# A decoder layer on one core: the product for dt turned round, the decay sums one block later, and VectorE and TensorE reordered around the output projection

**Profiler page.** One profiled execution on the slowest core, in us unless ns is written; L12 is line 12 of the kernel. 1 busy time (PEld: TensorE's weight loads), 2 busy tenths in 40 slices (PEclk: granted clock), 3 DMA queues, 4 the chain that ended last, 5 costly groups with the idle time before them and its releaser, 6 DMA issues.

```text
span 1159.4 us, 13609 instructions
## 1 busy us (share of the span) xinstructions
PE 1080.4 (93%) x5496; PEld 544.5 (47%) x5496; DVE 352.6 (30%) x554; ACT 202.5 (17%) x290; POOL 55.2 (5%) x61
## 2 busy tenths in 40 slices
PE   8999998999999989898989898989898989898986
PEld 7999987634434333433343333333333333333432
DVE  5988885313212121212121212121212121211212
ACT  5646454301010000000000000001000101010102
POOL 1001056100000000000000000000000000000000
PEclk8999999799999999999999999999999999999999
DMA  9755589679999999999999999999999999999994
GB/s 272 276 182 167 179 324 347 252 274 370 429 428 426 428 427 431 427 428 431 427 428 429 427 431 427 429 430 427 429 428 427 431 427 429 429 427 429 428 418 177
DMA packets 60065, 441.50 MB, mean 381 GB/s; under 512 B 6528, under 2 KB 29180, under 8 KB 35132
## 3 DMA queue, kind: packets, MB, share of 16 engines
q1 hardware_dynamic: 57980, 436.87, 91.5%
q0 software_dynamic: 464, 3.69, 0.8%
q10 hardware_dynamic: 1584, 0.43, 0.2%
HBM read 439.90 MB, written 1.06 MB: 380 GB/s over the span
## 4 chain that ended last, share of the span: by engine, by line
PE 61%; DMA 34%; DVE 1%; ACT 1%; issue 1%; POOL 1%; SPq 1%; ACTq 0%; DVEq 0%; POOLq 0%
PE ps L1654 35%; DMA ring<-in_w_gate_up 34%; PE ps L1639 6%; PE ps L1414 4%; PE ps L1415 4%; PE ps L1420 4%; PE ps L1732 2%; PE ps L1554 1%; PE ps L1558 1%; PE ps L1555 1%; PE ps L1511 1%; PE ps L1770 1%; PE ps L1726 1%; ACT whi L744 1%; POOL wlo L636 0%
## 5 line engine op out<-in xcount | busy, mean ns | idle before, releaser
L1654 PE MATMUL ps<-ring,work 128*64 128x512 f32 x3040 | 693.7, 608 | 59.0 <-DMA ring<-in_w_gate_up 54.8
L1654 PEld LDWEIGHTS ps<-ring,work 128*64 128x64 f32 x3040 | 226.2, 140 | 499.2 <-issue 480.5
L1313 DVE TENSOR_SCALAR work<-ps 128x512 f32<-128x512 f32 x32 | 22.1, 692 | 435.0 <-PE ps L1654 434.4
L906 ACT ACTIVATE work<-work 128x512 f32<-128x512 f32 x32 | 20.2, 631 | 538.6 <-DVE work L1313 537.1
L1338 DVE TENSOR_TENSOR work<-work,ps 128x512 f32<-128x512 f32 x60 | 41.3, 688 | 223.5 <-PE ps L1770 223.5
L1414 PE MATMUL ps<-xg,whi 128*128 128x256 f32 x352 | 88.5, 288 | 0.4 <-ACT whi L744 0.4
L1415 PE MATMUL ps<-xg,whi 128*128 128x256 f32 x352 | 87.7, 286 | 0.0
L744 ACT ACTIVATE whi<-work 128x1024 fp32r<-128x1024 f32 x60 | 60.1, 1051 | 64.2 <-PE ps L1420 47.5
L1639 PEld LDWEIGHTS ps<-work 128*128 128x128 f32 x512 | 63.8, 199 | 14.4 <-issue 14.4
L1414 PEld LDWEIGHTS ps<-xg,whi 128*128 128x128 f32 x352 | 68.6, 195 | 0.9 <-issue 0.9
L1415 PEld LDWEIGHTS ps<-xg,whi 128*128 128x128 f32 x352 | 68.7, 195 | 0.2 <-issue 0.2
(11 more groups left out here) (211 smaller groups left out, 630.9 us busy)
## 6 DMA issues: line engine op xcount, KB each, us to landing
ring<-in_w_gate_up SPq DMA_DIRECT2D x123, 2048.0 KB, 26.5
ring<-in_w_down SPq DMA_DIRECT2D x59, 2048.0 KB, 26.8
work<-in_w_in SPq DMA_DIRECT2D x22, 1024.0 KB, 5.6
work<-in_w_out SPq DMA_DIRECT2D x8, 1024.0 KB, 5.0
ring<-in_w_down SPq DMA_DIRECT2D x8, 1024.0 KB, 7.0
ring<-in_w_gate_up SPq DMA_DIRECT2D x6, 1024.0 KB, 24.8
ring<-acum_scratch POOLq DMA_DIRECT2D x1, 2048.0 KB, 10.1
work<-in_w_gate_up SPq DMA_DIRECT2D x1, 2048.0 KB, 12.9
```

The source lines that it names most:

```text
L1654: mm = pe.matmul(ps[a * 64:a * 64 + 64, bank, :], lhs[:, a * 64:a * 64 + 64], w[a], start=first, stop=last, skip_group_check=True)
```

**Starting point.**

- median of 3 executions: 1162.36 us (1161.06 to 1162.97)
- profiled execution: 1161.15 us, span 1159.4 us
- TensorE busy: 1080.4 us (93%)
- VectorE busy: 352.6 us (30%)
- ScalarE busy: 202.5 us (17%)
- data read from HBM: 439.90 MB, 380 GB/s over the span
- chain that ended last: PE 61%, DMA 34% (all of it ring<-in_w_gate_up)

**Computes.**

```python
xn = rms_norm(h, norm1_w)
proj = xn @ w_in                              # (256, 1024) @ (1024, 5648)
z, xbc, dt_raw, g_b, g_c, u = split(proj)     # dt_raw: 16 heads
xbc = silu(causal_depthwise_conv(xbc, ssd_conv_w) + ssd_conv_b)
dt  = softplus(dt_raw + dt_bias)
acum = cumsum(dt * -exp(a_log))               # per chunk of 128 tokens
y_ssd = gated_group_rms_norm(ssd_scan(...), z, ssd_norm_w, 2)
y_sc  = rms_norm(g_b * conv(g_c * u), sc_norm_w)
h = h + concat([y_ssd, y_sc]) @ w_out         # (256, 2048) @ (2048, 1024)
xn2 = rms_norm(h, norm2_w)
logits = xn2 @ w_router + b_router            # top 4 of 32 experts
h = h + sum over the 4 experts of gate * ((up + 1) * swish(gate_) @ w_down + b_down)
out = rms_norm(h, final_norm_w)
```

**Patch.** The product for dt takes w_in's 16 dt columns as the stationary operand and the 256 tokens of x as the moving one, eight products in place of sixteen; the result has heads on partitions, so VectorE copies it out and TensorE transposes it back after block 0. The decay sums (cumulative sums of dt times a) go from behind A block 1 to behind A block 2, on both engines. VectorE splits its half of the fourth w_out block ahead of its sums of squares, and its half of the sixth ahead of the first additions to h. TensorE makes the columns of square sums after the third product of the fourth w_out block, not after the second. Bias products that were issued three, four or six times are issued once, and one group of three is dropped.

```diff
@@ VectorE
             split_lo(0)
+            dve.wait_ge(dt_ps, 1)
+            dve.tensor_copy(dtT[0:HEADS, :], ps[0:HEADS, 3, 0:T]).then_inc(dtT_ready, 1)
             split_lo(1)
-            dve.wait_ge(dt_ps, 1)
+            dve.wait_ge(dt_ps, 2)
             dve.wait_ge(dt_rows_loaded, 32)
             chain.step(dve.tensor_tensor(dt_y.rearrange("p (c e) -> p c e", c=TT),
-                                         ps[:, 2:4, 0:HEADS],
+                                         ps[:, 2, 0:TT * HEADS].rearrange("p (c e) -> p c e", c=TT),
                                          spread(dtb_row, 1, TT), ALU.add))
...
-                if b == 1:
+                if b == 2:
                     dve.wait_ge(acum_ps, 1)
...
+            split_lo(LAST + 3)
             for g in range(GROUPS):
                 dve.wait_ge(g_squared, g + 1)
                 chain.step(dve.tensor_tensor(sq_ssd[:, 4 * g:4 * g + 2, :], sq_ssd[:, 4 * g:4 * g + 2, :],
                                              sq_ssd[:, 4 * g + 2:4 * g + 4, :], ALU.add))
                 dve.tensor_tensor(sq_ssd[:, 4 * g, :], sq_ssd[:, 4 * g, :], sq_ssd[:, 4 * g + 1, :], ALU.add)\
                     .then_inc(g_summed, 1)
-            split_lo(LAST + 3)
...
+            split_lo(LAST + 5)
             dve.wait_ge(mix_rstd_ready, 1)
             add_group(0, 0)
-            split_lo(LAST + 5)
             split_lo(LAST + 6)
@@ TensorE
-                for t in range(TT):
-                    mm = pe.matmul(ps[:, 2 + t, 0:HEADS], xnT[:, k, t * P:t * P + P], wdt[:, k, :],
-                                   start=(k == 0), stop=(k == KD - 1))
+                mm = pe.matmul(ps[0:HEADS, 3, 0:T], wdt[:, k, :], xnT[:, k, :],
+                               start=(k == 0), stop=(k == KD - 1))
             mm.then_inc(dt_ps, 1)
...
+                elif b == 2:
+                    pe.wait_ge(dtx_ready, 1)
                 w_in_block(b, b % 4)
-                if b == 1:
+                if b == 0:
+                    pe.wait_ge(dtT_ready, 1)
+                    for t in range(TT):
+                        mm = pe.transpose(ps[:, 2, t * HEADS:t * HEADS + HEADS],
+                                          dtT[0:HEADS, t * P:t * P + P], ident[0:HEADS, 0:HEADS])
+                    mm.then_inc(dt_ps, 1)
+                if b == 2:
                     pe.wait_ge(adt_ready, 1)
...
-                        if (i, r) == (3, 2):
+                        if (i, r) == (3, 3):
                             square_sums()
...
-            bias(0, (2,) * 3)
+            bias(0, (2,))
             hT_half(1, 1)
-            bias(0, (3,) * 3, None)
+            bias(0, (3,), None)
             logits(1, (1,)).then_inc(logit_ps, 1)
-            bias(0, (0,) * 6)
+            bias(0, (0,))
...
-                if isinstance(rnd, int):
-                    bias(g0, (1,) * 3, None)
                 gather(g0, 0)
                 if isinstance(rnd, int):
-                    bias(g0, (1,) * 4, 1)
+                    bias(g0, (1,), 1)
```

More of the change, by code:

```diff
@@ L302, in hybrid_layer @@
         dt_ps = sem("dt_ps")
+        dtT_ready = sem("dtT_ready")
         dtx_ready = sem("dtx_ready")
```

**Outcome.** Run time went down by 0.62%.

The kernel with the change takes 1155.24 us in the median of 4 executions (1152.94 to 1155.37), beside 1161.89 us for the kernel before (1161.06 to 1162.97, 4 executions). The ratio is 0.9938, 95% interval 0.9920 to 0.9955. Run again later, in five rounds on one chip, it took 1154.87 us against 1159.23 us: ratio 0.9959, interval 0.9945 to 0.9973. So the change saves about 4.4 to 6.7 us. The profiled execution of after took 1152.94 us, its span 1151.2 us against 1159.4 us.

A forecast was written before the change was run, and what follows sets the result against it. Until the expert-weight stream becomes dense, TensorE's order was taken to set the pace, later the stream. Savings of 1.7, 3.9 and 2.2 us sum to 7.8 us, less half a microsecond: 1155.1 us, within 1151.8 to 1159.0.

The forecast's parts named there:

- the carrying: Before the first expert: TensorE's own order sets the pace, so what is saved there moves the end by as much.
- the fourth w_out block: 175 to 177 us: VectorE's split put first removes 2.2 us standing still and 1.7 us at lower clock, 3.9 us.
- The sixth block's split: In the w_out stage: moving this split should bring nothing, since it wasn't what was waited for.
- The dt product: From 16 to 21 us, into block 0: denser TensorE keeps the clock up, about 1.7 us saved.
- the half microsecond: Taken off the summed savings for new waits, at no named place in the kernel.
- The repeated bias products: Routing stage: bias products in front of the gather and shorter waits elsewhere save 2.2 us.
- the strongest way to lose: Routing and first experts run longer at half speed without repeats; with block 0 delayed too, 1166 us; slower had chance 0.04.

**Why the prediction came out right.**

**What bounds the kernel.** The forecast said that what is saved ahead of the first expert moves the end by as much, since the stream of weights becomes dense only once TensorE frees slots. The traces bear this out: the first pair's result came 9.88 us earlier, and in the stream that distance was still there. In eight traces of seven kernels the last pair's second products start 849.5 to 849.9 us after the first pair's result, however early that came. But the two profiled executions end only 8.2 us apart: with the change TensorE stood still for 1.72 us ahead of those last products, the mean granted clock was 0.62 in their first 4 us, and they took 15.46 us against 13.95 us. Five of the eight traces show this, with 15.3 to 17.0 us. So the carrying holds up to the tail, and the forecast had no term for the tail.

**The main cause: the fourth w_out block.** The forecast put 3.9 us here, 2.2 us of standing still and 1.7 us at the lower clock behind it. With the one line alone that puts VectorE's half of the fourth block ahead of its sums of squares, the stage from the scan's output to the last group's third addition took 45.73 us instead of 49.52 us, 3.8 us less: 2.3 us of standing still and, by the difference, some 1.5 us at the lower clock. The kernel's median fell from 1161.65 to 1155.72 us, ratio 0.9930 (0.9905 to 0.9956); that is 2.1 us more than the stage gained, and in times that spread over 11.4 us this rest isn't explained. With all three edits of the stage it took 45.09 us, 4.4 us less, the granted clock stayed at 1.00 between 175 and 179 us, and the kernel's median was 1156.43 us. The wait behind those sums, and the fall of the clock that it led to, is the main cause of the outcome, and the kernel in which nothing else is changed shows it.

**The sixth block's split.** The forecast said that it would bring nothing. This step was wrong, by little: together with the later place of the square sums it brought 0.64 us of the stage, some 0.5 us of it at the sixth block itself. With its half left behind the additions, VectorE finished it at 186.84 us, 2.67 us after it had begun, and TensorE stood still for about 0.4 us at that time. The reason given, that it wasn't waited for, was read from the kernel before, where TensorE came to that block 4.8 us later (191.37 against 186.59 us with this stage's edits).

**The dt product.** The forecast said that with the new product the clock would stay up, worth 1.7 us. The clock did: block 0 took 6.47 to 6.49 us in all four traces with the new product, and 7.28 to 7.96 us in the four with the old one. The term was mis-sized. From the start of block 0 to the start of the w_out stage the new product saves 1.15 us against the profiled kernel before, and 0.5 us against three other traces with the old product. What reduced it: in those three the clock was back by 20 us rather than at 21 us, so that less was lost; and the new order has delays of its own. With the change TensorE waits within block 0 for VectorE's low half (the first low product starts at 18.65 us, 0.36 us behind the product ahead of it, where the others follow one another by 0.12 us), the two transposes hold up the products behind them by 0.41 us (3.29 us from one group of low products to the next instead of 2.88 us), and some 0.2 us more goes around 66 us in all four traces with the new product. The last two are about the half microsecond that the forecast took off for new waits. The wait for ScalarE's high half ahead of block 0 is no part of it: it is 0.8 to 1.0 us with the new product and 1.07 us in those three traces with the old one. Alone, this part of the change took 1159.58 us against 1161.65 us, which is within the uncertainty (ratio interval 0.9956 to 1.0013).

**The repeated bias products.** The forecast put 2.2 us here, 1.5 us of it read from one profiled execution, and named it as the strongest way to lose that the repeats might hold the clock up. Both are partly true. The stage from the last w_out group to the first pair's addition took 72.2, 72.5 and 72.9 us in the three traces without repeats, and 70.5, 70.6, 74.2, 76.8 and 76.8 us in the five with them. Where the clock held, the stage with repeats was about 2 us shorter than the mean of 72.5 us without them; where it fell, it was 1.6 to 4.3 us longer, on the path as the forecast had it. With nothing but the repeats dropped from the kernel before, the median was 1160.08 us against 1161.65 us, a ratio whose interval (0.9958 to 1.0005) includes no change. On one chip the whole change took 1154.87 us in the median, and with its repeats put back 1156.48 us, but 1150.84 us in its best execution. So the term of 2.2 us is near the 1.6 us between the medians in either comparison, which neither shows beyond doubt, and wrong as a fixed sum: it stands for two cases, 4.6 us gained in the profiled pair and a loss of about 2 us where the clock holds. What decides whether it holds isn't shown. Without repeats the times lie within 2.7 us of one another or less; in the kernel before they spread over 11.4 us.

**The sum.** The forecast of 1155.1 us met 1155.24 us, and that closely by luck. In the profiled pair the stage up to w_out gained 1.2 us, the w_out stage 4.4 us and the stage behind it 4.6 us, less 0.35 us because block 0 began later: 9.9 us at the first pair's result, of which the tail took 1.7 us back. So a smaller gain from dt and a loss in the tail stood against larger gains in the w_out and routing stages. The same kernel before had a median of 1161.9, 1161.7 and 1159.2 us in three batches, so that the saving lies between 4.4 and 6.7 us by the medians.

The Trainium skill, "TensorE: Matmul & The Clock Gate", section "What's actually happening", says of the matmuls at the low clock: "And it's run-variable". The traces agree: with the very same program up to there, block 0 with the old product took 7.96 us in one execution and 7.28, 7.31 and 7.32 us in three others.

**What to carry to other kernels.**

When an engine splits its time between a block that TensorE needs next and sums that are needed later, put the block first: the wait cost twice here, 2.3 us while TensorE stood still and some 1.5 us at the lower clock behind it. Products that are there only to keep TensorE busy should be judged on the spread of many executions, not on one trace; here the best time, 1150.84 us, came with them, and a median 1.6 us longer, though the intervals overlap. In a kernel whose second half is a stream, follow a fixed event of the first half through both traces (here the first pair's addition): it tells the parts of a change apart where times that spread over 1% can't. Then look at the tail by itself, as what was gained ahead can be lost there.

**What the runs showed of the hardware.**

- The same kernel takes 1154.5 to 1165.9 us on one chip in 22 executions, and the traces of kernels with the repeated products differ most in the routing stage, 70.5 against 76.8 us, where the granted clock stays at 1.00 in the first case and falls to 0.50 in the second.
- In the stretch with the dt product (11.3 to 16 us) TensorE was busy for 3.67 to 4.40 of 4.70 us in the four traces with the product that moves 16 columns, and from 16 to 18 us the granted clock was 0.50 to 0.64. In the four traces with the product that moves 256 columns it was busy for 3.85 to 4.70 us, and the granted clock was 1.00 in both stretches.
- VectorE's addition of 128x256 elements took 2.51 us while GpSimd's subtraction was running, and 0.43 us after it. The Trainium skill, "SBUF — State Buffer", section "SBUF: two separate sides", says that VectorE and GpSimd take a shared pair of ports as an exclusive lock, and that whichever starts first holds it for the whole instruction. The trace agrees: in the kernel with the w_out edits alone GpSimd's subtraction stands from 169.94 to 174.08 us, 4.14 us where the one before it took 2.43 us, as two VectorE instructions run beside it first, up to 171.83 us. VectorE's next addition, begun at 171.86 us, took 2.50 us and ended 0.28 us behind the subtraction; the next addition of that size took 0.43 us.
